# A bidirectional delta-rule scan: inverting 32x32 diagonal blocks, and another order inside the scan steps

## The chip, the cores and the metric

The kernel runs on one core of one Trainium2 chip. The metric is the device time of one execution in microseconds; the median of three runs is given with their smallest and largest.

## The reference, cut to what matters

One layer of a backbone for 128 context tokens and 256 latent tokens: one input projection feeds a bidirectional RWKV-7 scan (branch A) and grouped-query attention (branch B); both are merged, projected and followed by a top-4-of-32 mixture of experts. The change touches the scan alone. It has 8 heads of 64, and per token and head it does this, once forward and once backward:

```python
def step(S, xs):
    r_t, w_t, k_t, v_t, kk_t, a_t = xs
    sa = jnp.einsum("bhvk,bhk->bhv", S, kk_t)
    S = (S * w_t[:, :, None, :] - sa[..., None] * (kk_t * a_t)[:, :, None, :]
         + v_t[..., None] * k_t[:, :, None, :])
    return S, jnp.einsum("bhvk,bhk->bhv", S, r_t)
```

The outputs of the two directions are added (`y = ys[0] + ys[1]`). The context scan starts from zero and its two final states are outputs of the kernel; each latent scan starts from the state given for its direction.

## The kernel before, in words

The kernel goes from adaLN and the input projection over attention to the scan, then to group norm, merge, output projection, routing and the experts, whose weights are streamed. SP, whose queue issues the weight loads, waits at line 552 until the scan's last output sum (`yrd`), and loads after it what the later stages need, then the experts' weights.

The scan works in chunks of 64 tokens (`HC`). A tile of 128 tokens holds two chunks. Three **pairs** run one after the other: (forward, tile 0) with (backward, tile 0), which is the context, then (forward, tile 1) with (backward, tile 2), then (forward, tile 2) with (backward, tile 1). Direction is `d`, tile `j`. Each direction has four PSUM banks, `bk(d, 0)` to `bk(d, 3)`. In one pair:

1. Wait for the previous pair (lines 907 to 909), low-rank products (914), decays and gates on VectorE (from 1728) and ScalarE, cumulative decays (926 to 929), transposes (938), Gram products (950), masked on VectorE into `AM` (1760). Beside them a piece of the attention branch's up projection (`up_a`).
2. Inversion of a unit triangular matrix of 64x64 for each of 8 heads and 2 chunks (128 rows hold two blocks). VectorE forms the inverse of the blocks of size 2, `XT` (1766, 1767), and its transpose `XM` (1769). Then levels `l` = 1 to 5 double the block size: product P = A X on TensorE (968), masked by level on VectorE to `PM` (1777), product D = X PM (971), `XT` minus it (1781), transpose (1784). `quads` runs 16 matmuls of 64x64, alternating between the two halves of the array. Directions take turns.
3. The products WT (980) and UV (983) with the inverse, copied by ScalarE; VectorE makes the bonus products meanwhile (1786, 1787).
4. Two steps `k` = 0, 1, one chunk each: WT times state and query times state (986 to 999, `wsm`), UU on VectorE (1795 where there is no state yet, else 1799), state update on TensorE (1000 to 1012) and VectorE (1809, 1814, in place in `S0C`), output sums on TensorE (1013 to 1020), one direction after the other, and on VectorE (1828, 1832, 1834); between the steps the bonus is reduced (1790).
5. In pair 0 the final states are transposed (1021 to 1030), copied by ScalarE (1390) and stored.

The group norm begins at line 1843.

```python
                    for d, j in pair:
                        b = chunk_of(k, d)
                        v = values_of(j)
                        for h in range(HR):
                            out = bk(d, 1)[rows_of(b), h * HD:(h + 1) * HD]
                            mm(out, AM[d][rows_of(b), h, 1, :], UU[d][rows_of(b), h, :], True, False)
                            last = mm(out, AM[d][rows_of(b), h, 3, :], v(h, b), False, True)
                        last.then_inc(S["yout"], 1)
```

Of the kernel before, what the change touches and what calls it, by code (L numbers as in the profile page):

```python
# [20 lines left out]
BF16 = mybir.dt.bfloat16  # L21
# [3 lines left out]
U16 = mybir.dt.uint16  # L25
# [7 lines left out]
NT = 3  # L33
# [41 lines left out]
HC = 64  # L75
NB = 3
# [27 lines left out]
def constants():  # L104
# [26 lines left out]
    lev = []  # L131
    for d in range(2):
        for l in range(LEVELS):
            same = (sm >> (l + 1)) == (ch >> (l + 1))
            tb, sb = (sm >> l) & 1, (ch >> l) & 1
            lev.append(same & ((sb == 0) & (tb == 1) if d == 0 else (sb == 1) & (tb == 0)))
    lev.append(sm == ch)
# [20 lines left out]
def build(nc, a, o):  # L158
    ctx = ExitStack()
    with ctx:  # L160
# [18 lines left out]
        level16 = sb("level16", [P, (2 * LEVELS + 1) * HC], U16)  # L179
        gramm = gram16[:, :].bitcast(BF16).rearrange("p (d n) -> p d n", d=2)  # L180
        levelm = level16[:, :].bitcast(BF16).rearrange("p (l n) -> p l n", n=HC)
# [71 lines left out]
        XM, XT = two(3072, HR, HC), two(3584, HR, HC)  # L253
# [3 lines left out]
        PM, GM, UV, UU = (two(6144 + i * DR, HR, HC) for i in range(4))  # L257
        KD = two(7680, DR)
        WT, BON = two(8192, 4, P), two(3072, DR)
        S0C = two(8704, 4, HD)  # L260
        stin = [at(first, 640 + d * 4 * P, 4 * P, rows=HD) for d in range(2)]
# [90 lines left out]
        cachekv stored aqk kdupd qtr ktr qTa kTv smm nmax prob rinv ptr ptc pv ya tg ttr tcA  # L352
        tcV kkss kkr stld sttr stev lora lt1 ltanh lw lcum lexp rqd bkd ttr4 rqT wsm s0p gram am yout
        yrd twod st2 sftr sfcp sfout lnld gld gps yfin ytr yTc upm upad mga mrg mtr mTc wout g1l x1s
        h2out h2tr h2Tc lg tabled summed sqd b32 b3d cmpd idxm idxc xgd xtm xtc gmm mult hi thd actd atm atc
        yc yo fin chain uud rsc gpn zfill chain2v modrow condq routeq""".split()
# [56 lines left out]
        NP, NX = LEVELS - 1, 2 * LEVELS - 1  # L413
# [63 lines left out]
        def _(sp):  # L477
# [78 lines left out]
            for dst, src in ((lnw, "rw_ln_w"), (lnb, "rw_ln_b")):  # L556
                sp.dma_start(dst, a[src].broadcast_to([P, DR])).then_inc(S["lnld"], 16)
# [158 lines left out]
        def _(pe):  # L716
# [151 lines left out]
            pe.wait_ge(S["tcA"], 2)  # L868
            pe.wait_ge(S["tcV"], 1)
# [33 lines left out]
            bank_block = lambda bank: lambda h, b: bank[rows_of(b), h * HC:(h + 1) * HC]  # L903
            values_of = lambda j: lambda h, b: zbuf[rows_of(b), j, ZV + h * HD:ZV + (h + 1) * HD]

            for p, pair in enumerate(pairs):
                if p:
                    pe.wait_ge(S["yrd"], n_step(p - 1, 1, 1))
                    pe.wait_ge(S["rsc"], n_copied(p - 1, 1, 1))
                    pe.wait_ge(S["st2"], n_ended(p - 1, 1, 1))  # L910
                for i, (src, w) in enumerate(((twT, w2s), (adT, a2s))):
                    for d, j in pair:
# [42 lines left out]
                for d, j in pair:  # L955
                    pe.wait_ge(S["am"], 4 * (2 * p + d) + 4)
# [4 lines left out]
                else:  # L961
                    up_a(p, 1, bk(0, 1))
                for l in range(1, LEVELS):
                    for d, j in pair:
# [3 lines left out]
                        quads(bank_block(bk(d, 0)), blocks(AM[d], 0), blocks(XM[d])).then_inc(s_p[d], 1)  # L968
                    for d, j in pair:
                        pe.wait_ge(s_pc[d], NP * p + l)  # L970
                        quads(bank_block(bk(d, 2)), blocks(PM[d]), blocks(XT[d])).then_inc(s_d[d], 1)
# [13 lines left out]
                for k in range(2):  # L985
                    for d, j in pair:
# [5 lines left out]
                        for i in range(2):  # L992
                            for c in range(4):
                                for par in range(2):
                                    r = rows_of(par)
                                    l = QRT[d][r, c, 1, rows_of(b)] if i else WT[d][r, c, rows_of(b)]
                                    o0 = 4 * HC * i + c * HC
                                    last = mm(bk(d, 2 + par)[rows_of(b), o0:o0 + HC], l, S0C[d][r, c, :])
                            last.then_inc(S["wsm"], 1)
# [1134 lines left out]
```

## Time and profile before

| | |
|---|---|
| median of 3 runs | 1624.02 us (1620.69 to 1624.89) |
| profiled execution, span | 1626.1 us |
| TensorE busy (PE) | 1471.8 us, 91% |
| VectorE busy (DVE) | 524.1 us, 32% |
| ScalarE busy (ACT) | 262.0 us, 16% |
| GpSimd busy (POOL) | 100.1 us, 6% |
| DMA | 510.78 MB, mean 314 GB/s |

Of the profiled execution only its span is known, no separate time. In the rows, PE is TensorE's matmul, PEld its weight load, DVE VectorE, ACT ScalarE, SP the engine whose queue issues most loads, and a name with a q at its end an engine's sequencer. A timeline row gives start and length in us, engine, line, operation, output<-input, shape and the number of instructions, and in brackets the idle time before and what ended it. A row of a window gives the stretch, its length, for each of PE, PEld, DVE, ACT and POOL its busy time and number of instructions, then the granted TensorE clock (1.00 is 2.4 GHz, 0.50 is 1.2 GHz), the DMA engines' share and GB/s.

### The profile page before, as it was taken

What the parts mean: (1) busy time and instruction counts of PE and PEld (TensorE: products, weight loads), DVE (VectorE), ACT (ScalarE), POOL (GpSimd) and SP (SyncE); (2) the same over time, 40 slices, a digit from 0 to 9 for tenths busy, and PEclk for the clock granted to TensorE, in tenths of its full rate; (3) what the DMA queues carried; (4) which work ended last, traced back from release to release, by engine and by line L of the source; (5) the groups of instructions that cost most, each with busy time, mean ns of one, the idle gap of its engine ahead of it and who ended that gap; (6) DMA issues with size and microseconds to landing.
All of it is one profiled execution on the core that took longest, in us unless ns stands there. A gap on an engine that the chain in (4) does not pass through costs nothing.

```text
span 1626.1 us, 26117 instructions
## 1 busy us (share of the span) xinstructions
PE 1471.8 (91%) x10008; PEld 709.2 (44%) x10009; DVE 524.1 (32%) x976; ACT 262.0 (16%) x514; POOL 100.1 (6%) x191
## 2 busy tenths in 40 slices
PE   4899998988997977999989999999999998998994
PEld 1677666767783452333323333333332332332331
DVE  2564544777777652101101101101011011110126
ACT  0332333221300210101101101101111010110110
POOL 1000000000001000000000000000000000000021
PEclk8899998999897977999999999999999999999996
DMA  9556835000016486999999999999999999999995
GB/s 363 201 191 238 324 133 187 2 9 3 2 55 218 148 353 278 420 421 421 422 421 421 422 421 421 422 421 422 422 420 422 421 421 421 420 422 422 421 406 189
DMA packets 97928, 510.78 MB, mean 314 GB/s; under 512 B 14752, under 2 KB 17072, under 8 KB 45160
## 3 DMA queue, kind: packets, MB, share of 16 engines
q1 hardware_dynamic: 82680, 480.08, 72.7%
q10 hardware_dynamic: 10336, 17.18, 2.8%
q0 software_dynamic: 4848, 12.59, 2.1%
q8 instruction: 50, 0.82, 0.2%
q14 instruction: 14, 0.11, 0.0%
HBM read 491.03 MB, written 22.71 MB: 316 GB/s over the span
## 4 chain that ended last, share of the span: by engine, by line
PE 64%; DMA 15%; DVE 10%; SPq 7%; issue 3%; ACT 1%; POOL 0%; DVEq 0%; ACTq 0%; POOLq 0%
PE bank L718 51%; PE bank L722 10%; SPq L595 6%; DMA ring<-w_moe_in 5%; DMA work<-w_moe_in 3%; DMA spare<-w_moe_in 3%; PE bank L725 3%; DVE work L2052 1%; DMA zbuf<-w_ada 1%; DMA work<-rows_d,dest 1%; DVE work L1781 1%; DVE work L1760 1%; DVE work L2053 1%; DVE work L1784 1%; ACT work L1235 1%
## 5 line engine op out<-in xcount | busy, mean ns | idle before, releaser
L718 PE MATMUL bank<-work 64*64 64x64 f32 (+3 forms) x5134 | 534.0, 355 | 39.0 <-DMA work<-w_moe_in 9.6
L718 PEld LDWEIGHTS bank<-work 64*64 64x64 f32 (+2 forms) x5134 | 246.4, 137 | 289.4 <-issue 235.8
L718 PE MATMUL bank<-ring,work 128*64 128x512 f32 (+1 forms) x1376 | 352.4, 606 | 17.0 <-DMA ring<-w_moe_in 10.9
L2046 DVE TENSOR_SCALAR work<-bank 128x512 f32<-128x512 f32 x39 | 27.0, 692 | 752.1 <-PE bank L718 752.1
L718 PEld LDWEIGHTS bank<-ring,work 128*64 128x64 f32 (+1 forms) x1376 | 115.4, 145 | 224.8 <-issue 192.8
L1235 ACT ACTIVATE work<-bank 128x512 f32<-128x512 f32 (+2 forms) x223 | 110.6, 513 | 561.5 <-PE bank L718 323.1
L722 PE MATMUL bank<-parts 128*128 128x512 f32 (+1 forms) x720 | 167.1, 386 | 3.0 <-DVE parts L448 3.0
L718 PE MATMUL bank<-zbuf,work 64*64 64x64 f32 (+2 forms) x966 | 139.1, 387 | 12.7 <-DMA zbuf<-w_moe_in 4.7
L722 PEld LDWEIGHTS bank<-parts 128*128 128x128 f32 x720 | 128.5, 190 | 33.6 <-issue 5.2
L1462 ACT ACTIVATE work<-work 128x512 f32<-128x512 f32 x39 | 24.6, 630 | 468.9 <-DVE work L2046 468.9
L718 PEld LDWEIGHTS bank<-zbuf,work 64*64 64x64 f32 (+2 forms) x966 | 65.2, 141 | 76.3 <-issue 58.5
L725 PE MATMUL bank<-ident,work 128*128 128x128 f32 (+1 forms) x340 | 67.1, 315 | 22.1 <-DVE work L2053 11.3
L448 DVE TENSOR_TENSOR parts<-ring,parts 128x1024 fp32r<-128x1024 f32 (+1 forms) x40 | 45.7, 1145 | 75.9 <-ACT parts L443 75.9
L725 PEld LDWEIGHTS bank<-ident,work 128*128 128x128 f32 (+1 forms) x340 | 47.5, 177 | 49.4 <-DVE work L2053 32.5
L718 PE MATMUL bank<-spare,work 128*64 128x512 f32 (+1 forms) x256 | 62.0, 563 | 3.2 <-ACT work L1235 2.2
L683 POOL TENSOR_TENSOR half<-half 128x1 f32<-128x1 f32 x38 | 7.0, 185 | 844.0 <-PE bank L725 831.1
L718 PE MATMUL bank<-first,work 128*64 128x512 f32 x208 | 53.0, 611 | 1.9 <-DMA first<-w_moe_in 1.9
L443 ACT ACTIVATE parts<-ring 128x1024 fp32r<-128x1024 f32 (+1 forms) x40 | 39.6, 994 | 76.7 <-PE bank L722 72.7
L2052 DVE TENSOR_SCALAR work<-bank 128x256 f32<-128x256 f32 x78 | 32.9, 421 | 55.3 <-PE bank L718 55.3
L670 POOL DMA_INDIRECT zbuf<-h_d,slots x39 | 41.0, 1052 | 19.8 <-issue 19.8
L718 PE MATMUL bank<-rowc 96*64 96x512 bf16 x234 | 39.9, 392 | 1.8 <-issue 1.8
L725 PEld LDWEIGHTS bank<-ident,zbuf 128*128 128x128 f32 x204 | 24.5, 153 | 37.8 <-issue 37.7
(264 smaller groups left out, 862.6 us busy)
## 6 DMA issues: line engine op xcount, KB each, us to landing
work<-w_moe_in SPq DMA_DIRECT2D x108, 1024.0 KB, 22.8
ring<-w_moe_in SPq DMA_DIRECT2D x84, 1024.0 KB, 25.6
work<-w_moe_out SPq DMA_DIRECT2D x64, 1024.0 KB
ring<-w_moe_out SPq DMA_DIRECT2D x44, 1024.0 KB, 22.1
ring<-w_ada SPq DMA_DIRECT2D x11, 2048.0 KB, 7.7
zbuf<-w_moe_in SPq DMA_DIRECT2D x22, 1024.0 KB, 26.7
first<-w_moe_in SPq DMA_DIRECT2D x21, 1024.0 KB
spare<-w_moe_in SPq DMA_DIRECT2D x21, 1024.0 KB
```

Of the source, the lines that this page charges most:

```text
L443: nc.scalar.activation(zpart(t, 0, n), z_quarter(t), ACT.Copy).then_inc(S["hi"], 1)
L448: eng.tensor_tensor(zpart(t, 1, n), z_quarter(t), zpart(t, 0, n), ALU.subtract)\
L595: sp.dma_start(place_of(turn_e, c), src).then_inc(s_place[(WC * turn_e + c) % NPLACE], 16)
L670: gp.indirect_dma_start(xg, None, h2_d.rearrange("t (h n) -> (t h) n", h=2), bass.IndirectOffsetOnAxis(ap=slots[:, 0:1], axis=0), bounds_c ...
L718: return pe.matmul(out, l, r, start=start, stop=stop)
L722: return pe.matmul(out, l, r, start=start, stop=stop, skip_group_check=True)
L725: return pe.transpose(out, src, ident[0:n, 0:n])
L1235: cp = lambda out, src, scale=1.0: sc.activation(out, src, ACT.Copy, scale=scale)
L1462: sc.activation(th, gl, ACT.Tanh, scale=ALPHA / 2).then_inc(S["thd"], 1)
L1760: tt(dst, bk(d, 2 * par + i).rearrange("p (c n) -> p c n", c=2), gramm[:, d:d + 1, :].broadcast_to([P, 2, 4 * HC]), M).then_inc(S["am"], 1)
L2046: ts(gl, B[0], LIMIT, None, ALU.min).then_inc(S["thd"], 1)
L2052: LL(ts(uu[:, seg], B[1][:, seg], LIMIT, -LIMIT, ALU.min, ALU.max))
```

## The change

**Inversion.** Levels 1 to 4 work only on the 32x32 blocks on the diagonal, kept compact in `XC`, `XM` and `PM` (each 128x256 instead of 128x512). `diagonal_gram` is new: 32 small matmuls per direction (4 x 2 x 4) that compute the diagonal Gram blocks transposed, straight into `XC`'s form. `eighths` does a product of levels 1 to 4 with 32 matmuls of 32x32. Level 5 joins two blocks of 32 to one of 64 by `across`, 16 matmuls, without masks: ScalarE copies P to `PM` and writes the off-diagonal quarter of `XT`, VectorE the diagonal ones. The level masks shrink to 32 columns.

**Scan steps.** TensorE first multiplies WT with the state alone, then updates the states, then does the query products of both directions in turn (new semaphore `qrm`), then the output sums of both directions in turn. The states alternate between two buffers, `S0C` and `S0D`. VectorE does the states of step 0, the bonus reduction, the states of step 1, and only then the output sums of both steps. The waits at a pair's start are split: the one for the output sums now stands ahead of the second low-rank product. The final-state transposes, their copies and stores move from the end of pair 0 into pair 1, behind the up projection. Some semaphores are merged.

TensorE, cut:

```diff
+            def diagonal_gram(d):
+                for c in range(4):
+                    for par in range(2):
+                        r = rows_of(par)
+                        for q in range(4):
+                            last = mm(bk(d, 2 * par)[part(q), part(c)], BKT[d][r, 0, c, part(q)], QRT[d][r, c, 0, part(q)])
+            def eighths(bank, l, r):
+                for h in range(HR):
+                    for q in range(4):
+                        last = mm(bank[part(q), part(h)], l(q, h), r[part(q), h, :])
+            def across(bank, d, l, r, into):
+                for h in range(HR):
+                    for b in range(2):
+                        src, dst = 2 * b + (d if into else 1 - d), 2 * b + (1 - d if into else d)
+                        last = mm(bank[part(dst), part(h)], l(src, dst, h), r[part(src), h, :])
...
                 if p:
-                    pe.wait_ge(S["yrd"], n_step(p - 1, 1, 1))
-                    pe.wait_ge(S["rsc"], n_copied(p - 1, 1, 1))
                     pe.wait_ge(S["st2"], n_ended(p - 1, 1, 1))
                 for i, (src, w) in enumerate(((twT, w2s), (adT, a2s))):
+                    if p and i:
+                        pe.wait_ge(S["yrd"], n_step(p - 1, 1, 1))
+                        pe.wait_ge(S["rsc"], n_copied(p - 1, 1, 1))
...
                 for d, j in pair:
+                    pe.wait_ge(S["am"], 4 * (2 * p + d) + 2)
+                    diagonal_gram(d).then_inc(S["gdiag"], 1)
+                for d, j in pair:
                     pe.wait_ge(S["am"], 4 * (2 * p + d) + 4)
                     quads(bank_block(bk(d, 3)), blocks(AM[d], 2), values_of(j)).then_inc(s_u[d], 1)
...
-                        quads(bank_block(bk(d, 0)), blocks(AM[d], 0), blocks(XM[d])).then_inc(s_p[d], 1)
+                        if l <= SMALL - 1:
+                            ins = eighths(bk(d, 0), lambda q, h: AM[d][part(q), h, 0, part(q % 2)], XM[d])
+                        else:
+                            ins = across(bk(d, 0), d, lambda src, dst, h: AM[d][part(src), h, 0, part(dst % 2)], XM[d], True)
...
-                                    l = QRT[d][r, c, 1, rows_of(b)] if i else WT[d][r, c, rows_of(b)]
-                                    last = mm(bk(d, 2 + par)[rows_of(b), o0:o0 + HC], l, S0C[d][r, c, :])
+                                last = mm(bk(d, 2 + par)[rows_of(b), c * HC:(c + 1) * HC], WT[d][r, c, rows_of(b)], SS[k][d][r, c, :])
...
+                    for c in range(4):
+                        for d, j in pair:
...
+                                last = mm(bk(d, 2 + par)[rows_of(b), 4 * HC + c * HC:4 * HC + (c + 1) * HC],
+                                          QRT[d][r, c, 1, rows_of(b)], SS[k][d][r, c, :])
...
+                    for h in range(HR):
+                        for i in range(2):
+                            for d, j in pair:
+                                b = chunk_of(k, d)
+                                last = mm(bk(d, 1)[rows_of(b), h * HD:(h + 1) * HD], AM[d][rows_of(b), h, 1 + 2 * i, :],
+                                          values_of(j)(h, b) if i else UU[d][rows_of(b), h, :], i == 0, i == 1)
```

ScalarE and VectorE, cut:

```diff
+                for d, j in pair:
+                    sc.wait_ge(s_p[d], NP * p + SMALL)
+                    sc.wait_ge(s_d[d], NP * p + SMALL - 1)
+                    cp(flat(PM[d]), bk(d, 0)[:, 0:HR * QB]).then_inc(s_pc[d], 1)
+                for d, j in pair:
+                    sc.wait_ge(s_d[d], NP * p + SMALL)
+                    sc.wait_ge(s_x[d], NX * p + 2 * SMALL + 1)
+                    for b in range(2):
+                        r = slice(QB * (2 * b + d), QB * (2 * b + d + 1))
+                        cp(XT[d][r, :, QB * (1 - d):QB * (2 - d)], bk(d, 2)[r, 0:HR * QB].rearrange("p (h t) -> p h t", h=HR), -1.0)\
+                            .then_inc(s_x[d], 1)
...
+                for d, j in pair:
+                    halves_of = XT[d].rearrange("p h (i t) -> p h i t", i=2)
+                    own_half = levelm[:, 2 * SMALL + 1:2 * SMALL + 3, :].unsqueeze(1).broadcast_to([P, HR, 2, QB])
+                    tt(halves_of, XC[d].unsqueeze(2).broadcast_to([P, HR, 2, QB]), own_half, M).then_inc(s_x[d], 1)
+                for d in range(2):
+                    ve.wait_ge(s_x[d], NX * p + 2 * SMALL + 1)
+                    ve.wait_ge(s_d[d], NP * p + SMALL)
...
+                states_of(0)
+                both(*[ve.tensor_reduce(bonus[:, j, d, :], hv(BON[d]), X, A_) for d, j in pair])
+                states_of(1)
+                outputs_of(0)
+                outputs_of(1)
```

## Rows read from the trace of the kernel before

**Rows 1.** The page's first line: span and instructions of the profiled execution.
```profile
span 1626.1 us, 26117 instructions
```

**Rows 2.** SP queue waits, 480 to 700 us; a window of the expert stream.
```profile
SPq L557 <- DVE ky L1832: 45.1, 1, 45.1
...
700.00:1300.00 600.00, 573.19 (x2664) 197.93 (x2662) 71.91 (x144) 68.36 (x144) 37.24 (x96) 0.98 1.02 421
```

**Rows 3.** Timeline (start, length, what, idle before): a level, pair 0; a 128x256 operation.
```profile
315.94 1.15 PE L718 MATMUL bank<-work 64*64 64x64 f32 x32 [0.53 <-DVE work L1784]
...
320.88 1.15 PE L718 MATMUL bank<-work 64*64 64x64 f32 x32 [0.53 <-DVE work L1784]
...
335.24 0.42 DVE L1814 TENSOR_TENSOR work<-bank,smallc 128x256 f32<-128x256 f32 x1 [0.83 <-PE bank L718]
```

**Rows 4.** Timeline, pair 0: first products of level 1; direction 0, last subtraction.
```profile
306.38 4.02 PE L718 MATMUL bank<-work 64*64 64x64 f32 x128
...
329.26 0.69 DVE L1781 TENSOR_TENSOR work<-work,bank 128x512 f32<-128x512 f32 x1 [0.24 <-PE bank L718]
```

**Rows 5.** Windows of 0.1 us: in the output sums, in the WT product.
```profile
336.90:337.00 0.10, 0.10 (x5) 0.10 (x4) 0.00 (x0) 0.00 (x0) 0.00 (x0) 1.00 0.00 0
...
330.30:330.40 0.10, 0.10 (x19) 0.10 (x16) 0.10 (x1) 0.00 (x0) 0.00 (x0) 1.00 0.00 0
```

**Rows 6.** DMA queues (packets, MB, share) and engines over the scan, 276 to 498.
```profile
q8 instruction: 33, 0.54, 1.0%
...
276.00:498.50 222.50, 197.89 (x4164) 163.92 (x4164) 163.44 (x284) 50.09 (x103) 0.00 (x0) 0.94 0.04 13
```

**Rows 7.** DMA, 403 to 411 us; TensorE behind both waits; the window between.
```profile
GB/s 0 0 0 82 0 0 0 0 0 0 0 0 0 0 0 0 0 0 0 0 0 82 0 0 0 0 0 0 0 0 0 0 0 0 0 0 0 0 82 0
...
406.20 1.91 PE L718 MATMUL bank<-work 64*64 64x64 f32 x64 [0.42 <-issue]
...
461.22 1.84 PE L718 MATMUL bank<-work 64*64 64x64 f32 x55 [0.56 <-issue]
...
406.05:460.70 54.65, 50.22 (x889) 40.46 (x889) 38.82 (x72) 15.36 (x33) 0.00 (x0) 0.91 0.12 41
```

**Rows 8.** Timeline of VectorE: steps and ends of the three pairs.
```profile
333.53 0.87 DVE L1795 TENSOR_SCALAR work<-work 64x512 f32<-64x512 f32 x2
...
341.46 1.55 DVE L1799 SCALAR_TENSOR_TENSOR work<-bank,work 64x256 f32<-64x256 f32 x4
...
353.40 0.69 DVE L1728 TENSOR_TENSOR work<-bank,rowc 128x512 f32<-128x512 f32 x1 [4.24 <-PE bank L718]
...
407.49 1.55 DVE L1799 SCALAR_TENSOR_TENSOR work<-bank,work 64x256 f32<-64x256 f32 x4 [1.34 <-PE bank L718]
...
415.75 1.54 DVE L1799 SCALAR_TENSOR_TENSOR work<-bank,work 64x256 f32<-64x256 f32 x4
...
427.82 2.54 DVE L1728 TENSOR_TENSOR work<-bank,rowc 128x512 f32<-128x512 f32 x4 [2.23 <-PE bank L718]
...
480.56 0.75 DVE L1799 SCALAR_TENSOR_TENSOR work<-bank,work 64x256 f32<-64x256 f32 x2 [0.67 <-PE bank L718]
...
489.88 1.54 DVE L1799 SCALAR_TENSOR_TENSOR work<-bank,work 64x256 f32<-64x256 f32 x4
...
498.54 0.69 DVE L1843 TENSOR_REDUCE stat<-ky 128x8 f32<-128x512 f32 x1
```

**Rows 9.** DMA issues, 446 to 466 us: count, KB each, us to landing.
```profile
ring<-w_out SPq DMA_DIRECT2D x1, 2048.0 KB, 9.0
```

**Rows 10.** Timeline of TensorE: transposition of the final states, end of pair 0.
```profile
349.31 1.24 PE L725 MATMUL bank<-ident,work 128*64 128x128 f32 x8 [1.65 <-DVE ky L1832]
```

**Rows 11.** Windows (PEclk last but two): before and in clock drops.
```profile
415.00:418.50 3.50, 2.29 (x81) 2.16 (x76) 2.89 (x8) 1.30 (x4) 0.00 (x0) 0.97 0.03 7
418.50:428.50 10.00, 9.23 (x77) 7.36 (x71) 3.09 (x7) 0.00 (x0) 0.00 (x0) 0.50 0.01 2
...
493.50:498.50 5.00, 3.51 (x36) 3.32 (x35) 2.88 (x6) 0.00 (x0) 0.00 (x0) 0.50 0.01 2
```

More of the change, by code:

```diff
@@ L75 @@
 HC = 64
+QB = HC // 2
+SMALL = LEVELS - 1
 NB = 3
@@ L131, in constants @@
     lev = []
+    sq, cq = s % QB, np.arange(QB)[None, :]
     for d in range(2):
-        for l in range(LEVELS):
-            same = (sm >> (l + 1)) == (ch >> (l + 1))
-            tb, sb = (sm >> l) & 1, (ch >> l) & 1
+        for l in range(SMALL):
+            same = (sq >> (l + 1)) == (cq >> (l + 1))
+            tb, sb = (sq >> l) & 1, (cq >> l) & 1
             lev.append(same & ((sb == 0) & (tb == 1) if d == 0 else (sb == 1) & (tb == 0)))
-    lev.append(sm == ch)
+    lev.append(sq == cq)
+    lev += [np.broadcast_to(sm // QB == i, (P, QB)) for i in range(2)]
     out["c_level"] = np.concatenate(lev, 1).astype(np.uint16) * np.uint16(0x3F80)
@@ L256, in build @@
         EQ, ER, EN = (two(6144 + i * DR, DR) for i in range(3))
-        PM, GM, UV, UU = (two(6144 + i * DR, HR, HC) for i in range(4))
+        PM, S0D = two(6144, HR, QB), two(6400, 4, HD)
+        GM, UV, UU = (two(6656 + i * DR, HR, HC) for i in range(3))
         KD = two(7680, DR)
@@ L1006, in _ @@
                             for c in range(4):
-                                for par in range(2):
-                                    h = 2 * c + par
-                                    out = bk(d, 0)[rows_of(par), c * HD:(c + 1) * HD]
-                                    mm(out, BK[d][rows_of(b), 0, h * HD:(h + 1) * HD], UU[d][rows_of(b), h, :], True, False)
-                                    last = mm(out, BK[d][rows_of(b), 1, h * HD:(h + 1) * HD], v(h, b), False, True)
-                            last.then_inc(S["twod"], 1)
@@ new lines, in _ @@
+                            last.then_inc(S["twod"], 1)
+                    for c in range(4):
+                        for d, j in pair:
+                            if not started(p, k):
+                                continue
+                            b = chunk_of(k, d)
+                            for par in range(2):
+                                r = rows_of(par)
+                                last = mm(bk(d, 2 + par)[rows_of(b), 4 * HC + c * HC:4 * HC + (c + 1) * HC],
+                                          QRT[d][r, c, 1, rows_of(b)], SS[k][d][r, c, :])
+                            if c == 3:
+                                last.then_inc(S["qrm"], 1)
@@ new lines, in _ @@
+                    for h in range(HR):
+                        for i in range(2):
+                            for d, j in pair:
+                                b = chunk_of(k, d)
+                                last = mm(bk(d, 1)[rows_of(b), h * HD:(h + 1) * HD], AM[d][rows_of(b), h, 1 + 2 * i, :],
+                                          values_of(j)(h, b) if i else UU[d][rows_of(b), h, :], i == 0, i == 1)
+                                if h == HR - 1 and i == 1:
+                                    last.then_inc(S["yout"], 1)
@@ L1822, in _ @@
                         y = yrw[r, j, :]
+                        if not first_touch(p, k, d):
+                            ve.wait_ge(S["yrd"], n_step(*touches[j, chunk_of(k, d)][0]))
                         if started(p, k) and first_touch(p, k, d):
```

144 lines of the change are left out of this document (71 added, 73 removed).

## The prediction

> **What bounds the kernel now.** I read the page first: the span is 1626.1 us [rows 1], 2.1 us over the median of the runs, 1624.0; the sum below is made against the span and then moved by those 2.1 us. Next I looked for what the scan can shift. Until the last output sum the SP queue stands 45.1 us at its wait for the scan (line 552; the row names line 557, the first load behind it), and once the expert weights stream, the DMA engines are full to the end [rows 2]. So the part behind the scan starts when the scan ends, and a microsecond won or lost in the scan is one in the time. The scan runs from 276.0 to 498.5 us.
>
> In it I read the timeline. One level of the inversion takes 4.94 us (315.94 to 320.88) [rows 3]: four products of 16 matmuls, each recorded as 32 matmuls and 32 weight loads and taking about 1 us, and on VectorE six operations of about 0.7 us [rows 4]. Neither is idle for long; the two directions take turns. From the first product of level 1 to the end of direction 0's last subtraction, when the WT product can begin, it is 306.38 to 329.95, so 23.6 us [rows 4], once per pair, three pairs.
>
> Two more views matter. **Pace of small matmuls:** in 0.1 us, 4 weight loads are under way in the output sums on one tile of the array and 16 in the WT product on four [rows 5]; the inversion's products lie between, on two tiles, with 128 records in 4.02 us [rows 4]. The more tiles a sequence alternates between, the faster its instructions run, with no floor reached so far. A sum on one tile thus takes twice as long as the same on two. **Code:** the instruction queue brings 33 packets of 16 KB in the scan, against 2 x 4164 records on TensorE: one packet per 252 records, so it is TensorE's code [rows 6]. And TensorE waited for code twice, about 0.5 us each time, in stretches that the profile puts down to "issue": before 406.20 and, in the middle of a product, before 461.22. Between them lie 2 x 889 records, 7.06 packets' worth, so both waits stand at the same place of a packet. Around the first one the packets start at 403.6, 407.2 and 410.6 [rows 7]. The code that began to load at 403.6 was usable at 406.2 (2.6 us), and the next packet was asked for about 1.0 us after TensorE had entered it. I read this as two packets' room: a new one is fetched when the next-to-last is entered. Then TensorE cannot lastingly run more than 252 records per 3.6 us, 14.3 ns each. The inversion needs 256 records per 4.94 us now, so it is just under that ceiling.
>
> **The change, part by part.**
>
> *Inversion.* Levels 1 to 4 now multiply 32x32 blocks: 32 matmuls per product instead of 16, so 128 records instead of 64, 512 per level. Level 5 works across the blocks with 16 matmuls per product, 256 records. Sum 4 x 512 + 256 = 2304 against 5 x 256 = 1280. VectorE's operations shrink from 128x512 to 128x256, 0.42 us [rows 3], six per level, 2.5 us, and stop being the limit. The matmuls themselves are short: half the streamed columns on four tiles. On one tile a record takes 60 ns, twice the 30 of two tiles; if that halves with the columns, 64 records on four tiles take 64 x 30 / 4 = 0.5 us, and if it doesn't, 0.95 us. But the code doesn't come that fast: 2304 records are 9.1 packets. When level 1 begins, the up projection ahead of it, few and long matmuls, has given the fetch time to fill up, so between one and two packets are there; I take 1.4. The other 7.7 come at 3.6 us each, 27.9 us, and about 1.6 us go by before the first request and behind the last product: **29.5 us instead of 23.6, +5.9 per pair, +17.7**. What the trace doesn't show is a stretch that stays at this ceiling; bounded by the rows: 3.4 us per packet, the shortest distance seen, gives +4.4 per pair, and no ceiling at all gives 15 us (rival 1). I take 3.6, from the one clean wait.
> In the third pair the load of w_out (2 MB, 9.0 us to landing) lies in the inversion [rows 9], and the packet before the wait at 461.22 started in it. It will again delay one or two packets: +2 (0 to +5).
>
> *Blocks on the diagonal ahead of it.* 64 small matmul records per direction, run while VectorE masks the grams; the second direction's stand in TensorE's order before the up projection: +0.2 to 0.5 us per pair. XC and its transposition are half as long on VectorE, hidden by the up projection. In pair 1 the eight transposes of the final states, 1.24 us [rows 10], now stand behind the up projection on TensorE: +1.3. Their copies and the two state stores move with them on ACT, which has nothing else to do before level 5. Together +2.1.
>
> *Level 5 on ACT.* Two copies and four quarter-height ones instead of VectorE's masks and subtractions, of the same order as 0.42 us each; VectorE's own two masks of XT run beside the products. Behind the WT products the same copies as before; nothing: the code ceiling covers it.
>
> *Scan steps.* Per step TensorE now does: the state product without the query part (16 matmul records per direction, 0.48 us at the two-tile pace of 30 ns), a wait of 0.65 us for VectorE's UU (0.78 us), the state updates (32 records, 0.96 us each direction), the query part of both directions on four tiles (32 records, 0.48 us), the outputs of both directions in turn, so on two tiles (64 records, 1.92 us instead of 3.8). From UU to the next UU: 0.96 + 0.65 + 1.92 + 0.48 + 1.92 = 5.9 us. VectorE no longer stops for the outputs between the steps. Before: 341.46 - 333.53 = 7.9, 415.75 - 407.49 = 8.3, 489.88 - 480.56 = 9.3 [rows 8]. In pair 0 step 0 has no state yet, but the same outputs: 5.8; in pair 2 I take 6.0. **-2.1, -2.4, -3.3, sum -7.8.**
>
> *Ends of the pairs.* The deferred sums come last on VectorE: in pair 0 from UU of step 1 on 1.6 (UU) + 2.3 (update and states) + 1.4 + 3.0 (sums) = 8.3 us to the next pair's first operation, in pair 1 7.0, in pair 2 7.6 to the end. Before, 353.40 - 341.46 = 11.9, 427.82 - 415.75 = 12.1, 498.54 - 489.88 = 8.7 [rows 8]; in pair 0 the transposes and copies of the states stood between. **-3.6, -5.1, -1.1, sum -9.8.** The last two hold a drop of TensorE's clock to 1.2 GHz, 418.5 to 428.5 and beyond 493.5 [rows 11]. That such a drop comes again would return 4 us; I count half, +2.
>
> The sum: +17.7 + 2 + 2.1 - 7.8 - 9.8 + 2 = **+6 us**: 1632 for the span, **1630** for the runs. The scan's reordering gains 18 us and the inversion gives it back.
>
> **Rivals.**
> 1. *The code comes fast enough* (not slower). More than two packets fit, or are asked for earlier, and the two waits had another cause. Then a level takes about 3.15 us: VectorE's two halves of 0.85, two products of 0.5, 0.25 of TensorE's pipeline and 0.05 of signalling; the inversion 2.9 + 3 x 3.15 + 3 = 15.3 us, -8.3 per pair. Sum: -25 + 2.1 - 7.8 - 9.8 - 1 (WT to UU) = -42, 1582; with products of 0.95 us (4 us a level) 1594. For it: no stretch shows the ceiling lastingly. Against it: both waits at one place of a packet, and none of the spacings under 3.4 us.
> The Trainium skill says this outright ("Runtime: NRT & Kernel Launch", section "Instruction fetch mechanics"): TensorE's instruction memory is 128 KiB, refilled in 16 KiB blocks while the current one runs, and crossing a boundary is mostly hidden. By that rule the time would be 1582. The trace agrees on the 16 KB and not on hidden: two waits of half a microsecond at boundaries. The same section also speaks of only two lines, which the waits bear out.
> 2. *The same ceiling, but milder*: 3.2 us per packet when nothing else holds the queue, or more than 1.4 packets at hand. -9 for the inversions and no drop of the clock: 1618.
> 3. *The clock falls in the inversion.* TensorE would work 1 us of each 3.6. Before it fell at 418.5, TensorE had been busy 2.29 of 3.5 us [rows 11]. In the inversion the code hides it. Behind it the two-tile products go from 30 to about 53 ns: 160 matmul records a step, some 3.5 us, and 1.5 us in the UV products. With drops as long as those seen, about 4.5 per pair: +13.5 instead of +2, 1642.
> 4. *The products of 32x32 blocks are slow by themselves*: at 30 ns per matmul record a product lasts 1.9 us, four 7.6 us a level, 34 us per inversion: 1643. It decides from some 24 ns on; rows 5 show 15 for four tiles, so little speaks for it.
>
> **How the numbers follow.** About 0.3% (4.9 us) can be told from no change. The forecast, code-bound at 3.4 to 3.8 us a packet, 0.52: 1630, own range 1620 to 1642; about 0.21 of it lies within 0.3% of 1624 and 0.31 above. Rival 1: 0.17, all faster. Rival 2: 0.13, half faster, half same. Rival 3: 0.14 and rival 4: 0.04, slower. Faster 0.17 + 0.07 = 0.24, same 0.21 + 0.06 = 0.27, slower 0.49. The range leaves out rival 1 and the top of rival 3: 1605 to 1650.
>
> **What would show it.** Right: some 48 instruction packets in the scan instead of 33, 3.4 to 3.8 us apart throughout the inversion, idle time of TensorE put down to "issue" in the middle of products, with VectorE waiting for TensorE; levels of 7 us; the inversion near 29.5 us; steps of 5.9 us; the output products at 30 ns per record. Wrong: levels of 3 to 4 us with packets closer than 3 us, which is rival 1; or a granted clock of 0.5 through the scan steps, rival 3. If the steps don't shrink to about 6 us, the deferred sums cost where I took them as covered.

## The result and the profile after

The changed kernel takes 1641.64 us (median of 4 runs, 1636.06 to 1645.29), the kernel before beside it 1622.82 us: a ratio of 1.0114 (95% interval 1.0088 to 1.0140), 18.8 us between the medians or 1.1% slower. The forecast was 1630, 6 us slower, with 1620 to 1642 as its own range and 1605 to 1650 over all: the direction is right, the loss is three times the one forecast, and the time lies at the upper end of the forecast's own range.

The profiled execution of the changed kernel has a span of 1643.3 us, 17.2 us over the one in [rows 1]. Its page, first span and instructions, then TensorE and VectorE (busy time, share, instructions), then the instruction queue (packets, MB, share):

```profile
span 1643.3 us, 29978 instructions
...
PE 1457.2 (89%) x11928; PEld 693.1 (42%) x11929; DVE 497.1 (30%) x976; ACT 268.8 (16%) x532; POOL 99.8 (6%) x191
...
q8 instruction: 65, 1.06, 0.3%
```

TensorE has 1,920 more matmul records and is busy 14.6 us less; VectorE is busy 27 us less. Both engines have less to do, and the kernel is slower. There are 15 more instruction packets, all of them in the scan: 48 there (276 to 513 us) instead of the 33 of [rows 6].

SP's waits, same view as [rows 2]: the wait for the scan is longer by 7.8 us though SP came to it 6.3 us later.

```profile
SPq L562 <- DVE ky L1899: 52.9, 1, 52.9
```

VectorE's timeline of the changed kernel, the rows that answer to [rows 8]: UU of the first and the second step, then the first operation behind the pair.

```profile
342.82 0.42 DVE L1857 TENSOR_SCALAR work<-work 64x512 f32<-64x512 f32 x1 [0.93 <-ACT work L1281]
...
349.40 1.55 DVE L1861 SCALAR_TENSOR_TENSOR work<-bank,work 64x256 f32<-64x256 f32 x4 [0.57 <-PE bank L723]
...
357.42 1.27 DVE L1784 TENSOR_TENSOR work<-bank,rowc 128x512 f32<-128x512 f32 x2
...
420.52 0.75 DVE L1861 SCALAR_TENSOR_TENSOR work<-bank,work 64x256 f32<-64x256 f32 x2 [3.56 <-PE bank L723]
...
426.49 1.55 DVE L1861 SCALAR_TENSOR_TENSOR work<-bank,work 64x256 f32<-64x256 f32 x4 [0.59 <-PE bank L723]
...
433.28 2.58 DVE L1784 TENSOR_TENSOR work<-bank,rowc 128x512 f32<-128x512 f32 x4
...
499.20 0.75 DVE L1861 SCALAR_TENSOR_TENSOR work<-bank,work 64x256 f32<-64x256 f32 x2 [2.79 <-PE bank L723]
...
505.08 1.55 DVE L1861 SCALAR_TENSOR_TENSOR work<-bank,work 64x256 f32<-64x256 f32 x4 [0.54 <-PE bank L723]
...
512.59 0.69 DVE L1916 TENSOR_REDUCE stat<-ky 128x8 f32<-128x512 f32 x1
```

From these and [rows 8], with VectorE's first operation of pair 0 at 278.1 before and 278.7 after, the stages in us (before / after):

| | pair 0 | pair 1 | pair 2 | sum of the differences |
|---|---|---|---|---|
| pair's start to UU of step 0 | 55.4 / 64.1 | 54.1 / 63.1 | 52.7 / 65.9 | +30.9 |
| UU of step 0 to UU of step 1 | 7.9 / 6.6 | 8.3 / 6.0 | 9.3 / 5.9 | -7.1 |
| UU of step 1 to the next pair or the end | 11.9 / 8.0 | 12.1 / 6.8 | 8.7 / 7.5 | -10.4 |

The scan ends 14.05 us later (+13.4 from the table, +0.6 at the start). The part behind it takes 1130.7 us instead of 1127.6; in the profiles of the experiments below, which don't change that part either, it takes between 1123.8 and 1130.0 us, so these 3.1 us are not put down to the change.

The loss is all in front of UU. TensorE's timeline from level 1 of pair 0, and one row of pair 2; the bracket is the idle time before and what ended it:

```profile
307.51 2.37 PE L723 MATMUL bank<-work 32*32 32x32 f32 x231
311.73 0.98 PE L723 MATMUL bank<-work 32*32 32x32 f32 x89 [1.84 <-issue]
313.16 0.54 PE L723 MATMUL bank<-work 32*32 32x32 f32 x38 [0.44 <-DVE work L1841]
315.38 1.93 PE L723 MATMUL bank<-work 32*32 32x32 f32 x128 [1.69 <-issue]
319.11 2.32 PE L723 MATMUL bank<-work 32*32 32x32 f32 x127 [1.80 <-issue]
323.08 1.93 PE L723 MATMUL bank<-work 32*32 32x32 f32 x128 [1.65 <-issue]
...
465.96 1.39 PE L723 MATMUL bank<-work 32*32 32x32 f32 x85 [5.00 <-issue]
```

TensorE runs a packet's worth of code (128 matmul and 128 weight-load records) and then stands 1.6 to 1.8 us in these rows (2.1 us once further on), waiting for nothing that another engine does. When the packets come is seen in the DMA view, first over 306 to 341 us (40 slices of 0.875 us), then over 316 to 324 us (slices of 0.2 us); nothing else is loaded there:

```profile
GB/s 0 0 0 19 0 0 0 19 0 0 0 19 0 0 0 0 19 0 0 0 19 0 0 0 0 19 0 0 0 19 0 0 0 0 19 0 0 0 0 19
...
GB/s 0 0 82 0 0 0 0 0 0 0 0 0 0 0 0 0 0 0 0 0 0 82 0 0 0 0 0 0 0 0 0 0 0 0 0 0 0 0 0 0
```

Nine packets, 36 slices from the first to the last: 3.9 us each, and 3.6 to 4.1 us as long as TensorE waits for them. The packet of 316.5 is followed by the end of a wait at 319.11, 2.6 us later; the next packet starts at 320.3, 1.2 us after that; the next wait ends at 323.08, 2.8 us on. That is the same cycle as around the wait of [rows 7], now at every packet. The chain of waits from 306 to 337 us, by line, gives TensorE's wait for code 41%:

```profile
by line: PE bank L723 47.8%; issue 41.2%; DVE work L1841 5.9%; DVE work L1839 5.6%
```

TensorE's clock in this stretch, and one window in the output products of a step (columns as in [rows 5]; the clock is the last number but two):

```profile
310.00:320.00 10.00, 4.34 (x323) 3.98 (x325) 3.19 (x9) 0.00 (x0) 0.00 (x0) 0.68 0.01 3
320.00:330.00 10.00, 5.45 (x333) 4.78 (x322) 3.51 (x9) 0.00 (x0) 0.00 (x0) 0.50 0.03 5
...
425.20:425.30 0.10, 0.10 (x10) 0.10 (x8) 0.10 (x2) 0.10 (x1) 0.00 (x0) 1.00 0.00 0
```

TensorE was busy 4.3 of the 10 us in which the clock fell to 1.2 GHz, during level 2. While code is what TensorE waits for, that costs little or nothing: in pair 1 the clock is at 0.50 from 394 to 411 us, and the waits end 3.3 to 3.6 us apart there, no further than the packets come at full clock. In the output products 8 weight loads are under way in 0.1 us instead of the 4 of [rows 5]: two tiles instead of one.

### The profile page after: what moved, and what is told of

Its sections match the earlier page's. It is cut to its first block, busy times and chain, and to the rows that moved or that the text cites. A ratio compares the mean times of both kernels' runs of the same rounds, so it can differ in the third digit from the quotient of the medians.

```text
span 1643.3 us, 29978 instructions
## 1 busy us (share of the span) xinstructions
PE 1457.2 (89%) x11928; PEld 693.1 (42%) x11929; DVE 497.1 (30%) x976; ACT 268.8 (16%) x532; POOL 99.8 (6%) x191
## 4 chain that ended last, share of the span: by engine, by line
PE 64%; DMA 15%; DVE 8%; SPq 7%; issue 5%; ACT 1%; POOL 0%; DVEq 0%; ACTq 0%; POOLq 0%
PE bank L723 51%; PE bank L727 10%; SPq L600 7%; DMA ring<-w_moe_in 5%; DMA work<-w_moe_in 3%; DMA spare<-w_moe_in 3%; PE bank L730 3%; DMA zbuf<-w_ada 2%; DVE work L2125 1%; DMA work<-rows_d,dest 1%; DVE work L2126 1%; DVE work L1816 1%; ACT work L1281 1%; DVE ring L2138 0%; DMA rows_d<-work 0%
## 5 line engine op out<-in xcount | busy, mean ns | idle before, releaser
L723 PE MATMUL bank<-work 32*32 32x32 f32 (+5 forms) x7054 | 523.5, 324 | 69.5 <-issue 40.3
L723 PEld LDWEIGHTS bank<-work 32*32 32x32 f32 (+4 forms) x7054 | 236.0, 140 | 323.1 <-issue 277.4
L723 PE MATMUL bank<-ring,work 128*64 128x512 f32 (+1 forms) x1376 | 354.2, 607 | 17.9 <-DMA ring<-w_moe_in 11.8
L1281 ACT ACTIVATE work<-bank 128x256 f32<-128x256 f32 (+3 forms) x241 | 117.5, 502 | 570.2 <-PE bank L723 349.3
L723 PE MATMUL bank<-zbuf,work 64*64 64x64 f32 (+2 forms) x966 | 126.1, 382 | 8.7 <-DVE zbuf L2022 4.1
L723 PEld LDWEIGHTS bank<-zbuf,work 64*64 64x64 f32 (+2 forms) x966 | 55.2, 136 | 70.6 <-issue 58.8
```

The costliest lines, as they stand in the source:

```text
L723: return pe.matmul(out, l, r, start=start, stop=stop)
L1281: cp = lambda out, src, scale=1.0: sc.activation(out, src, ACT.Copy, scale=scale)
```

## Experiments

**The two halves of the change, each alone.** e1_order has the new order of the steps with the old inversion, e2_inv the new inversion with the old order:

```diff
# e1_order, against the changed kernel
-                            ins = eighths(bk(d, 0), lambda q, h: AM[d][part(q), h, 0, part(q % 2)], XM[d])
+                        quads(bank_block(bk(d, 0)), blocks(AM[d], 0), blocks(XM[d])).then_inc(s_p[d], 1)
...
-        PM, S0D = two(6144, HR, QB), two(6400, 4, HD)
+        PM, GM, UV, UU = (two(6144 + i * DR, HR, HC) for i in range(4))
+        S0D = [at(work, 2 * DIR + d * 256, 4, HD) for d in range(2)]
...
# e2_inv, against the kernel before
-                        quads(bank_block(bk(d, 0)), blocks(AM[d], 0), blocks(XM[d])).then_inc(s_p[d], 1)
+                            ins = eighths(bk(d, 0), lambda q, h: AM[d][part(q), h, 0, part(q % 2)], XM[d])
...
```

> The new order of the scan steps with the inversion of 64x64 blocks as before. Theory code (the small blocks lose because TensorE's code doesn't come fast enough, and what the steps and the ends of the pairs gain is a matter of its own): the three inversions go back to 23 to 25 us from the first level-1 product to the end of direction 0's last subtraction; steps of 5.9 to 6.6 us from UU to UU, ends of 8.0, 6.8 and 7.5 us as in the changed kernel; the time is about 17 us under the kernel before, 1607 (1600 to 1612). Rival (the steps are short only because the inversion ahead of them lets the fetch or the clock recover): a third or more of the gain is missing, 1613 or more.

> The inversion on 32x32 blocks alone, the steps in the order before. Theory code: the inversions take 29 to 35 us as in the changed kernel, and what goes wrong around them (half clock in the WT and UV products) stays; the time is about 30 us over the kernel before, 1654 (1645 to 1660). Rival (it is the new order ahead of the inversion, fewer instructions behind which the fetch could fill up, that slows it): 1640 or less.

Measured: e1_order 1606.5 us, ratio to the kernel before 0.9879 (0.9855 to 0.9904); e2_inv 1659.66 us, 1.0196 (1.0169 to 1.0223). So the order alone gains about 20 us and the inversion alone loses about 32. The two ratios multiply to 1.0073 where 1.0114 was measured; in the scans of the traces, where the spread of the rest is left out, -19.0 and +31.5 us add up to +12.5 against +13.4. Both went as theory code said. VectorE's timeline of e1_order, UU of the three pairs' steps, next pairs and end:

```profile
333.15 0.88 DVE L1827 TENSOR_SCALAR work<-work 64x512 f32<-64x512 f32 x2
...
338.01 1.55 DVE L1831 SCALAR_TENSOR_TENSOR work<-bank,work 64x256 f32<-64x256 f32 x4 [0.57 <-PE bank L721]
...
346.03 1.27 DVE L1762 TENSOR_TENSOR work<-bank,rowc 128x512 f32<-128x512 f32 x2
...
400.75 1.55 DVE L1831 SCALAR_TENSOR_TENSOR work<-bank,work 64x256 f32<-64x256 f32 x4 [0.84 <-PE bank L721]
...
406.73 1.55 DVE L1831 SCALAR_TENSOR_TENSOR work<-bank,work 64x256 f32<-64x256 f32 x4 [0.64 <-PE bank L721]
...
471.65 1.55 DVE L1831 SCALAR_TENSOR_TENSOR work<-bank,work 64x256 f32<-64x256 f32 x4 [0.58 <-PE bank L721]
...
479.21 0.69 DVE L1886 TENSOR_REDUCE stat<-ky 128x8 f32<-128x512 f32 x1
```

The steps are 4.9 (pair 0), 6.0 and 5.9 us, the ends 8.0, 6.4 and 7.6; its inversions run at 4.9 us a level as in [rows 3]. The scan ends 19.3 us before that of [rows 8]. In e2_inv the same waits for code stand at the same products (one of them below), and the end of pair 0 is 11.8 us, 11.9 before the change:

```profile
311.44 0.98 PE L722 MATMUL bank<-work 32*32 32x32 f32 x89 [1.86 <-issue]
...
351.92 1.55 DVE L1857 SCALAR_TENSOR_TENSOR work<-bank,work 64x256 f32<-64x256 f32 x4
...
363.71 2.52 DVE L1778 TENSOR_TENSOR work<-bank,rowc 128x512 f32<-128x512 f32 x4 [4.08 <-PE bank L722]
```

**Half the instructions, the same columns.** In e4_half the inverse of every second head is not computed:

```diff
-                for h in range(HR):
+                for h in range(0, HR, 2):
...
-                        last = mm(bank[part(q), part(h)], l(q, h), r[part(q), h, :])
+                        last = mm(bank[part(q), QB * h:QB * h + 2 * QB], l(q, h), r[part(q), h:h + 2, :].rearrange("p a b -> p (a b)"))
```

> In levels 1 to 4 each matmul streams the columns of two heads through the block of the first (64 columns instead of 32), and half as many matmuls are issued: the same columns in all, half the instructions; the odd heads of the inverse are therefore not computed. Theory code: 256 records per level, 3.4 to 4.0 us a level instead of 7.2 to 8, the inversions 17 to 20 us, the whole program about 53 instruction packets instead of 65, the time 1600 to 1610. Rival (the matmuls or the clock are slow: columns decide): the levels stay at 7 us and the time within 4 us of the changed kernel's.

Measured, in one run: 1595.73 us, 53 instruction packets. TensorE's waits for code are all but gone in pair 0 (the longest in levels 1 to 4 is 0.82 us; one of 2.59 us is left in pair 2, where the load of w_out lies). VectorE's masks of P mark the levels. The first window covers levels 1 to 4 and the start of level 5, with the clock at 0.97; the second what follows, at 0.50:

```profile
308.47 0.87 DVE L1835 TENSOR_TENSOR work<-bank,level 128x256 f32<-128x256 f32 x2 [7.94 <-PE bank L723]
...
311.33 0.42 DVE L1835 TENSOR_TENSOR work<-bank,level 128x256 f32<-128x256 f32 x1
...
314.24 0.42 DVE L1835 TENSOR_TENSOR work<-bank,level 128x256 f32<-128x256 f32 x1
...
319.83 0.95 PE L723 MATMUL bank<-work 32*32 32x64 f32 x60 [0.82 <-issue]
...
307.70:323.50 15.80, 11.70 (x612) 9.54 (x612) 11.12 (x26) 2.07 (x5) 0.00 (x0) 0.97 0.02 4
323.50:328.00 4.50, 4.18 (x123) 4.12 (x124) 2.59 (x4) 1.87 (x6) 0.00 (x0) 0.50 0.02 4
```

Levels 1 and 2 take 2.9 us each and level 3 takes 3.1, less than the 3.4 to 4.0 expected; I put that down to the code at hand when level 1 starts. The columns were the same and the time went down by some 46 us (43 in the scans of the traces), more than expected: columns don't set the level. By itself this run doesn't tell a lack of code from matmuls that each take long. Against the second speak the 231 records that ran in 2.37 us where code was at hand, and the next run.

**A delay that should cost nothing.** If TensorE waits for code, VectorE can be late for free. e10_slack adds 5.5 us of useless work per pair to the chain between the products:

```diff
                         tt(XC[d], XC[d], by_head(bk(d, 2)), SUB).then_inc(s_x[d], 1)
+                        tt(UV[d], AM[d][:, :, 0, :], AM[d][:, :, 0, :], M)
```

> The changed kernel with one idle VectorE operation of 128x512 (0.69 us, its output is not used) between the subtraction and the transpose of each direction at levels 1 to 4: 5.5 us per pair on the chain that TensorE's next product waits for. Theory code (TensorE waits 1.2 to 2.1 us for code twice a level, and the delay falls into that wait): the time stays within 4 us of the changed kernel's 1641.6. Rival (the small products are slow to execute, and the chain of products and VectorE's operations sets the level): 12 to 16 us over it.

Measured: 1639.07 us, ratio 1.0097 (1.0062 to 1.0132), not to be told from the changed kernel's. One of TensorE's waits, now 1.21 us in place of the 1.6 to 1.8 above, then what TensorE waited for over 276 to 513 us (total, times, longest), first in the changed kernel, then in e10_slack:

```profile
316.83 1.93 PE L723 MATMUL bank<-work 32*32 32x32 f32 x128 [1.21 <-issue]
...
PE bank L723 <- issue: 39.2, 26, 5.0
...
PE bank L723 <- issue: 32.4, 24, 5.0
PE bank L723 <- DVE work L1842: 8.3, 12, 0.9
```

16.5 us of added work on VectorE cost nothing. Some 7 us of it show as a trade: TensorE waits that much less for code and that much more for VectorE's transposes (line 1842; 1.7 us in the changed kernel). The rest lay where VectorE had time to spare. The chain of products and VectorE's operations therefore doesn't set the level. Together with e4_half, with the cycle of packets and waits above and with the next run, this shows the cause.

**The load that lies in the third inversion.**

```diff
+            sp.wait_ge(s_x[1], 3 * NX)
             weights(("out", 1))
```

> The changed kernel, but the second load of w_out waits until pair 2's inverse is complete. Theory code with a shared path (the load's descriptors or data delay the code packets): the gap of 8.0 us between two packets in pair 2 falls to about 4, TensorE's wait of 5.0 us at level 1 to under 2, the time by 3 to 5 us. Rival (that long wait has another cause, or the late load is waited for at the output projection): no change, or up to 4 us slower.

Measured: 1637.83 us, ratio 1.0065 (1.0042 to 1.0089) where the changed kernel has 1.0114. In pair 2, start to UU takes 62.2 us instead of 65.9, and the wait of 5.00 us is one like the others:

```profile
460.14 0.95 PE L724 MATMUL bank<-work 32*32 32x32 f32 x85 [1.70 <-issue]
```

So a 2 MB load beside the code costs some 3.7 us there (pairs 0 and 1, where nothing was changed, differ by 0.7 and 1.2 us between the two profiles). The intervals of the two ratios touch, so the times alone don't settle it, and what their difference holds beyond 3.7 us is not explained by this stretch. The late load is not waited for, but it lies beside the steps of pair 2, where UU to UU takes 6.9 us instead of 5.9.

**Fewer instructions for the same 32x32 blocks.** e6_wide multiplies 64x64 blocks with the off-diagonal quarters masked to zero by 32 columns, so 256 records per level as before the change, with VectorE's compact operations; e7_wide_wout adds the later load.

```diff
+                    tt(AD[d], AM[d][:, :, 0, :].rearrange("p h (i t) -> p h i t", i=2), own, M)
...
-                            ins = eighths(bk(d, 0), lambda q, h: AM[d][part(q), h, 0, part(q % 2)], XM[d])
+                            ins = wide(bk(d, 0), AD[d], XM[d])
```

> The changed kernel, but levels 1 to 4 multiply with 64x64 blocks from which the off-diagonal 32x32 blocks are masked out (AD, and P masked into a 64 wide form): 16 matmuls of 64x32 per product, 256 records per level instead of 512; VectorE's mask of P is 128x512 again, its other operations stay at 128x256. Theory code: a level needs 3.6 to 4.2 us, bound by code at 3.4 to 3.9 us per packet, by the chain of one direction at about 3.8; the inversion 19 to 21 us a pair; the time 1590 to 1602, under that of the new order with the old inversion (1606.5). Rival (VectorE's chain or the clock, which fell when TensorE waited, binds at 4.9 us a level as before): 1604 or more.

> As e6_wide, with the second load of w_out after the last inverse. Theory code: the load takes some 2 us less of the third inversion's code, 1 to 4 us under e6_wide. Rival (with half the records there is room enough for a late packet): no difference above 1 us.

Measured: 1607.88 us, ratio 0.9882 (0.9832 to 0.9931), and 1605.82 us, 0.9867 (0.9835 to 0.9898): clearly under the kernel before, but not under e1_order. The difference between the two can't be told from nothing. TensorE of e6_wide in levels 1 to 4 of pair 0 and in pair 2, then a window over the rest of the inversion in pair 2:

```profile
305.78 16.86 PE L725 MATMUL bank<-work 64*64 64x32 f32 x544
...
441.25 18.64 PE L725 MATMUL bank<-work 64*64 64x32 f32 x406 [1.76 <-issue]
...
450.00:466.00 16.00, 15.54 (x389) 15.10 (x387) 7.31 (x14) 4.78 (x12) 0.00 (x0) 0.53 0.01 3
```

In pairs 0 and 1 the inversion has no wait for code left, and in pair 0 the levels take 4.04 us as expected, now bound by TensorE: 544 records in 16.86 us are 31 ns each, as with 64 columns in [rows 4]; half the columns bought nothing on two tiles. The Trainium skill ("TensorEngine Tiling (Array Packing)", section "Instruction Overhead") puts the overhead of each matmul at some 60 cycles and says that one column takes as long as 60. On two tiles the trace agrees in that 32 columns take as long as 64; on four tiles it doesn't: 1 us holds 65 records of 64 columns in e4_half (307.8 to 308.8) and 115 of 32 columns in the changed kernel (384.9 to 385.9), both at full clock. What the levels gain (2 to 3 us up to UU in every pair but one) is lost again elsewhere. In e6_wide's pair 2 one wait for code of 1.76 us is left, beside the load of w_out, and the clock is at half behind it: start to UU takes 59.8 us. In e7_wide_wout it takes 50.4, but now the load lies beside the following step, which takes 9.0 us, with a wait for code of 1.21 us in it and the clock down again (0.62 from 466 to 470). The expected 10 us didn't come.

**What the new order is made of.** Three parts of e1_order undone, one at a time:

```diff
# e8_inturn: output products of one direction after the other
-                    for h in range(HR):
-                        for i in range(2):
-                            for d, j in pair:
+                    for d, j in pair:
+                        for h in range(HR):
+                            for i in range(2):
# e9_sums: VectorE's output sums of step 0 ahead of the bonus
                 states_of(0)
+                outputs_of(0)
                 both(*[ve.tensor_reduce(bonus[:, j, d, :], hv(BON[d]), X, A_) for d, j in pair])
                 states_of(1)
-                outputs_of(0)
# e11_onebuf: one state buffer
-        SS = [S0C, S0D]
+        SS = [S0C, S0C]
...
-                            if k:
-                                ve.wait_ge(S["qrm"], n_started(p, 0, 1))
+                            ve.wait_ge(S["qrm"], n_started(p, k, 1))
```

> e1_order (new order, 64x64 inversion), but the output products of one direction after the other, so on one tile at a time. Theory tiles (records on one tile run at 60 ns, on two at 30): the products of a step take 3.8 us instead of 1.9, six times; steps of 7.8 us from UU to UU instead of 5.9, the ends of the pairs 1 to 2 us longer; the time 8 to 12 us over e1_order's 1606.5. Rival (the gain came from VectorE's sums being put off, and the products lie beside other work): under 3 us.

> e1_order, but VectorE does the output sums of step 0 ahead of the bonus and of step 1's states, as before the change. Theory tiles: UU of step 1 comes 1.5 to 3 us later in each pair, but the sums put off to the end, 1.4 to 3 us, are gone there, so the time is within 3 us of e1_order's 1606.5. Rival (putting off the sums is where the steps gained): 6 us or more over it.

> e1_order with one state buffer: VectorE's state sum waits for the query products instead of writing to the other buffer. Theory tiles (the query products take 0.48 us right behind the updates, and the output products of 1.9 us behind them cover what VectorE does later): 0 to 2 us over e1_order's 1606.5. Rival (the second buffer carries part of the gain): 4 us or more.

Measured: e8_inturn 1613.45 us, ratio 0.9909 (0.9877 to 0.9942); e9_sums 1618.79 us, 0.9957 (0.9938 to 0.9976); e11_onebuf 1614.2 us, 0.9934 (0.9906 to 0.9961). In the scan, from the first operation to the end, they take 6.5, 11.9 and 7.6 us more than e1_order's 201.5. The first went nearly as expected (steps of 7.8 and 7.4 us in pairs 1 and 2; 7 us over e1_order where 8 to 12 were expected), the other two did not: both came out by their rival. UU of the second step and the next pair in e9_sums, then the first state sum and UU in e11_onebuf:

```profile
341.37 1.54 DVE L1831 SCALAR_TENSOR_TENSOR work<-bank,work 64x256 f32<-64x256 f32 x4
...
350.83 1.27 DVE L1762 TENSOR_TENSOR work<-bank,rowc 128x512 f32<-128x512 f32 x2
```

```profile
407.53 0.42 DVE L1842 TENSOR_TENSOR work<-bank,work 128x256 f32<-128x256 f32 x1 [1.83 <-PE bank L721]
...
410.98 1.55 DVE L1831 SCALAR_TENSOR_TENSOR work<-bank,work 64x256 f32<-64x256 f32 x4
```

In e9_sums UU comes 6.9 us after the first, 2.1 later than in e1_order, and the end behind it is 9.5 us, not shorter but 1.5 longer. I read it so: the sums of step 0, put off, lie beside TensorE's products of step 1 and cost nothing there, while the sums of step 1 have to wait for those products in any case. Part of the longer end is the clock: TensorE idles 2.75 us until that UU, and its clock is down from 343 to 346 us (0.50). In e11_onebuf VectorE idles 1.83 us for the query products, and the state sums, the bonus reduction and UU, a chain of 5 us, all come later; I had set them beside TensorE's output products, but UU starts here with no idle time of VectorE before it, so VectorE is the one that is late. The three losses add up to 26 us against the 19 that the order gains in the scan: the parts need each other.

## Why the prediction was right, and where it was not

**What bounds the kernel** was right: a later end of the scan is a later end of the kernel, 14.05 us of the 17.2 between the two profiles.

**The code ceiling** was right as a mechanism. The forecast named 48 packets in the scan and waits put down to "issue" in the middle of products; both are there, and the cycle is the one read from [rows 7]: 2.6 to 2.8 us from a packet's start to usable code, 1.2 us to the next start. Rival 1 and with it the Trainium skill's sentence that crossing a boundary is mostly hidden ("Runtime: NRT & Kernel Launch", section "Instruction fetch mechanics") don't hold here: boundaries in the inversions cost 0.9 to 2.1 us each, and 5.0 us once. The two lines of which the same section speaks fit what is seen: 231 to 261 matmul records, with their weight loads about two packets' worth, run before the first wait.

**The term that was mis-sized** is the inversion: +5.9 us per pair plus 2 for the load of w_out, 19.7 in all. From the first product of level 1 to direction 0's complete inverse it now takes 31.6, 29.4 and 34.5 us against 23.6, 23.6 and 24.1, so +24.3. It starts at 307.51, 384.94 and 458.56; its end is shown by ScalarE's copies (the first two of four are direction 0's):

```profile
338.33 1.62 ACT L1281 ACTIVATE work<-bank 32x256 f32<-32x256 f32 x4 [0.47 <-PE bank L723]
...
413.56 1.57 ACT L1281 ACTIVATE work<-bank 32x256 f32<-32x256 f32 x4 [0.48 <-PE bank L723]
...
492.33 0.77 ACT L1281 ACTIVATE work<-bank 32x256 f32<-32x256 f32 x2 [0.47 <-PE bank L723]
```

The 3.6 us per packet, read from a single wait, nearly held: the six packets between the ends of the first and the seventh wait take 23.0, 21.0 and 22.9 us, so 3.8, 3.5 and 3.8 each (311.73 to 334.74, 390.01 to 410.96, 465.96 to 488.81). The rest, ahead of the first and behind the last of these, takes 8.6, 8.5 and 11.7 us, where the forecast leaves 7.9 (29.5 less six packets of 3.6). So pair 1 comes to the 29.5 of the forecast by luck: faster packets and longer ends cancel. In pair 2 the load cost 3.7 us by e5_wout, not 2, though within the 0 to 5 given.

**The step that failed** is the sentence that behind the inversion the code ceiling covers everything. From the inverse to UU it takes 0.1, 1.3 and 1.9 us longer (+3.3), and 3.2 us more pass ahead of the inversion (2.1 forecast). The WT and UV products that follow the inversion run mostly at half clock, in pair 0 as below, in the other pairs at 0.55 (415 to 420) and 0.62 (495 to 499); before the change it was 1.00 there:

```profile
341.00:345.00 4.00, 4.00 (x108) 4.00 (x106) 1.31 (x3) 1.68 (x5) 0.00 (x0) 0.57 0.01 4
```

In pair 0 UU of direction 1 comes 2.5 us after that of direction 0 and makes the first step 6.6 us long instead of 5.8. That the waits for code are what brought the clock down is not shown: in e4_half, nearly without them, it is at 0.50 at the same place. Rival 3 had the lower clock, but put most of its price in the steps: there the clock was back at 1.00 (the window at 425.2), and its 13.5 us were not paid.

**Steps and ends** came out: -7.1 us for -7.8, and -10.4 for -9.8. The 2 us kept for a drop of the clock at the ends of the pairs were not needed. Their reasons came out less well: I priced the order mainly by the two tiles, worth 6.5 us by e8_inturn, and e9_sums and e11_onebuf show that putting off the sums and the second buffer carry at least as much.

The sum was +17.7 + 2 + 2.1 - 7.8 - 9.8 + 2 = +6.2. Measured in the scan: +24.3 + 3.2 + 3.3 - 7.1 - 10.4 + 0.6 = +13.9, and 3.1 behind it that is not assigned. The time alone, 1641.64 us, would fit rivals 3 (1642) and 4 (1643) better than the forecast; it is the traces that tell them apart. **Rival 2** is out by its pace (3.2 us per packet), while its other half, more than 1.4 packets at hand, came true and was made up for by the longer ends. **Rival 4** is out as well: where code was at hand, 231 records of a 32x32 product ran in 2.37 us, 10 ns each.

## What to carry to other kernels

Cutting the work of each matmul while doubling their number can make a stage slower: count instructions per microsecond beside columns, and look for idle time put down to "issue" in the middle of a product with instruction packets at a steady distance. Where a change has two halves, price and run them apart: here the order alone is 1.2% faster than the kernel before (e1_order), and the other half hid it. Work that an in-order engine does between two steps is free only if it isn't the last to arrive; try putting it behind the next step's chain before making it cheaper.

## What was not expected of the hardware

- On two tiles a 64x32 matmul record takes as long as a 64x64 one (31 ns in e6_wide, 31 in [rows 4]); on four tiles the 32x32 ones took 10 ns, and those of 64 columns in e4_half about 15 (65 in 1 us).
- The clock fell to 1.2 GHz although TensorE's records covered nearly all the time: in e7_wide_wout 16.61 of 16.90 us were busy in 64x32 products at full clock, and behind them it was down. Two windows of that kernel, levels 1 to 4 of pair 0 and what follows:

```profile
307.70:324.60 16.90, 16.61 (x545) 16.02 (x544) 12.29 (x24) 0.60 (x1) 0.00 (x0) 1.00 0.02 4
324.60:332.00 7.40, 7.09 (x219) 6.99 (x221) 4.35 (x8) 4.18 (x11) 0.00 (x0) 0.57 0.02 4
```

  In e1_order the same stages with 64x64 products kept the full clock up to the end of pair 0. The busy share of the records alone doesn't tell when the clock falls; what does is left open.
- A 2 MB load beside the instruction packets stretched the distance of two of them to 8 us and TensorE's wait to 5.0 us.
